# One decoder layer on one core: another order at the middle of the up pass, and finished rows closed one a pair

**Trace summary.** The page is one execution under the profiler, slowest core; times in us unless marked ns, Lnnn a source line. Parts: engine busy times, 40 slices in busy tenths (PEclk is TensorE's granted clock), DMA queues, the critical chain, the costliest instruction groups (busy, mean ns, idle before and its releaser), DMA issues. The chain is left out here.

```text
span 2894.7 us, 38797 instructions
## 1 busy us (share of the span) xinstructions
PE 2614.8 (90%) x15328; PEld 2149.3 (74%) x15328; DVE 1690.3 (58%) x2423; ACT 991.9 (34%) x1722; POOL 227.4 (8%) x338
## 2 busy tenths in 40 slices
PE   6999999997588799799499996999999999989997
PEld 4898989995355666688377875788777777768885
DVE  4646455545757766455654547555456656676666
ACT  3434343333044455333444444444421111221211
POOL 1001000001011111111200001000000000120003
PEclk7999999998689899899799998999999999989998
DMA  7554645445285454455423232423322222343222
GB/s 245 166 152 132 182 124 172 121 150 161 83 221 143 125 159 131 148 174 156 134 88 117 88 116 88 141 95 113 123 96 88 88 88 88 128 165 117 87 104 102
DMA packets 335607, 376.07 MB, mean 130 GB/s; under 512 B 41693, under 2 KB 276228, under 8 KB 327229
## 3 DMA queue, kind: packets, MB, share of 16 engines
q1 hardware_dynamic: 314300, 329.91, 36.2%
q10 hardware_dynamic: 15520, 24.52, 2.3%
q0 software_dynamic: 5616, 19.29, 2.0%
HBM read 268.36 MB, written 106.25 MB: 129 GB/s over the span
## 5 line engine op out<-in xcount | busy, mean ns | idle before, releaser
L3216 DVE TENSOR_TENSOR y<-y,mlp_ps 128x1024 f32<-128x1024 f32 x240 | 292.9, 1220 | 241.3 <-PE mlp_ps L83 241.3
L81 PE MATMUL proj_ps<-h_hi,w_in_hi 128*128 128x262 f32 x1408 | 407.5, 289 | 10.1 <-DVE h_lo L688 8.2
L82 PE MATMUL proj_ps<-h_lo,w_in_hi 128*128 128x262 f32 x1408 | 402.4, 286 | 0.0
L83 PE MATMUL proj_ps<-h_hi,w_in_lo 128*128 128x262 f32 x1408 | 401.7, 285 | 0.0
L81 PEld LDWEIGHTS proj_ps<-h_hi,w_in_hi 128*128 128x128 f32 x1408 | 268.3, 191 | 20.1 <-issue 12.3
L82 PEld LDWEIGHTS proj_ps<-h_lo,w_in_hi 128*128 128x128 f32 x1408 | 269.6, 191 | 0.0
L83 PEld LDWEIGHTS proj_ps<-h_hi,w_in_lo 128*128 128x128 f32 x1408 | 268.5, 191 | 0.0
L2682 PE MATMUL mlp_ps<-h_rest_hi,w_hi 128*128 128x512 f32 x640 | 255.0, 399 | 0.0
L2683 PE MATMUL mlp_ps<-h_rest_lo,w_hi 128*128 128x512 f32 x640 | 251.3, 393 | 0.0
L2684 PE MATMUL mlp_ps<-h_rest_hi,w_lo 128*128 128x512 f32 x640 | 251.0, 392 | 0.0
L81 PE MATMUL mlp_ps<-w_hi,h_first_hi 128*128 128x512 f32 x512 | 201.7, 394 | 8.5 <-DVE y L3216 8.0
(11 more groups left out here) (553 smaller groups left out, 5141.6 us busy)
## 6 DMA issues: line engine op xcount, KB each, us to landing
w_in_raw<-in_w_in SPq DMA_DIRECT2D x88, 512.0 KB, 4.1
w_raw<-in_w_up SPq DMA_DIRECT2D x32, 1024.0 KB, 6.1
u_scratch<-u_rows SPq DMA_DIRECT2D x32, 1024.0 KB
w_raw<-in_w_down SPq DMA_DIRECT2D x32, 1024.0 KB, 5.0
u_rows<-u_scratch SPq DMA_DIRECT2D x32, 1024.0 KB, 7.0
proj_scratch<-chunk_out ACTq DMA_DIRECT2D x88, 256.0 KB, 2.0
w_ada_cols<-in_w_ada SPq DMA_DIRECT2D x8, 2048.0 KB, 8.1
qkv<-proj_scratch SPq DMA_DIRECT2D x16, 768.0 KB, 6.7
```

Source lines behind the costliest of these rows:

```text
L81: nc.tensor.matmul(out, whi, mhi, start=first, stop=False)
L82: nc.tensor.matmul(out, whi, mlo, start=False, stop=False)
L83: return nc.tensor.matmul(out, wlo, mhi, start=False, stop=last)
L3216: v.tensor_tensor(acc, acc, ps[:, b:b + 2], ALU.add).then_inc(s_y, 1)
```

**Starting point.**

| what | value |
|---|---|
| time, median of 3 runs | 2891.24 us (2890.22 to 2892.3) |
| the profiled execution's own time | 2896.42 us |
| its span | 2894.7 us |
| TensorE matmul busy, share of the span | 2614.8 us, 90% |
| VectorE busy | 1690.3 us, 58% |
| ScalarE busy | 991.9 us, 34% |
| GpSimd busy | 227.4 us, 8% |
| mean granted TensorE clock | 0.947 |

**Task.**

```python
def rmsnorm(x, w):
    xf = x.astype(jnp.float32)
    y = xf * lax.rsqrt(jnp.mean(xf * xf, axis=-1, keepdims=True) + EPS)
    return (y * w.astype(jnp.float32)).astype(x.dtype)
...
    h = rmsnorm(x, g_pre_ffn) * (1 + scale_f) + shift_f
    y = jnp.square(jax.nn.relu(h @ w_up)) @ w_down
    x = x + gate_f * rmsnorm(y, g_post_ffn)
    return x, new_conv, new_ssm.astype(dt), new_k, new_v
```

**Patch.** The second half of the up pass begins with the group of weights that the first half ended with (order 15, 1, 0, 2, ..., 14), so pair 16 loads and splits no weights; pair 15 prepares only the activations of the second half, which go through three staging buffers (two of `u_rows` and one of `w_raw`) with two sets of block sums, and the results of pair 15 are closed between the second and the third slice of activations. At pairs 0 and 16 the weights of the next pair are split in five steps a slice, the last slice's steps interleaved with the closing of products, and the next pair's products wait for three slices and then, at their last slice, for their own step. The sample tokens' jobs move from pairs 17 and 31 to pairs 15 and 18. In the down pass the finished rows of the first half and the sample's rows are closed one a pair, in pairs 17 to 25, instead of four in pair 16, four in pair 17 and the sample's rows in pair 17.

```diff
-        JOBS = {n: (n, n) for n in range(1, NG - 1)}
-        JOBS[NG + 1] = (NG, 0)
-        JOBS[NU - 1] = (NU - 1, NG - 1)
-        job_of = {raw: j + 1 for j, (raw, _) in enumerate(JOBS.values())}
+        GROUP = list(range(NG)) + [NG - 1, 1, 0] + list(range(2, NG - 1))
+        JOBS = list(range(1, NG)) + [NG + 2]
+        job_of = {n: j + 1 for j, n in enumerate(JOBS)}
         edges = lambda n: sum(e < n for e in EDGES)
-        by_slice = lambda n: n == 0 or n - 1 in EDGES
+        by_slice = lambda n: n == 0 or (n - 1 in EDGES and n != NG)
+        NL = NU - 1
+        load_of = lambda n: n if n < NG else n - 1
+        STEP = (1, 2, 2, 3, 4, 4, 5)
...
+        h_raw = lambda H, s: wr[:, 0] if (H, s) == (1, 1) else ur[:, (1, 2, 0, 1)[s] if H == 0 else (1, 0, 2, 1)[s]]
+        h_sum = lambda H, s: wsum if H == 1 and s % 2 else tp
...
-        LATE = {(NG + 1, 7): [SAMPLE]}
-        for t in range(KD):
-            LATE.setdefault((NG + t // 4, 2 * (t % 4)), []).append(t)
+        LATE = {(NG + 1 + i, 2): j for i, j in enumerate(FINAL_ORDER[:KD + 1])}
...
 # SyncE: loads of activations
                 def load_h(H, s):
...
+                    if (H, s) == (0, 3):
+                        sp.wait_ge(s_hl, 4)
+                    elif (H, s) == (1, 0):
+                        sp.wait_ge(s_us[1], 16 * 5)
+                    elif (H, s) == (1, 1):
+                        sp.wait_ge(s_wl, wbase[NG - 1])
+                        sp.wait_ge(s_sj, job_of[NG - 2])
+                    elif (H, s) == (1, 2):
+                        sp.wait_ge(s_us[2], 16 * 5)
+                    elif (H, s) == (1, 3):
+                        sp.wait_ge(s_hl, 16 + 4)
...
                 for n in range(NU):
-                    load_w(n + 2)
+                    if n <= NG - 3:
+                        load_w(n + 2)
+                    elif n >= NG + 1:
+                        load_w(n + 1)
                     if n >= 1:
                         store_u(n - 1)
                     if n == NG - 2:
                         load_h(1, 0)
+                        load_h(1, 1)
                     if n == NG - 1:
-                        for s in range(1, 4):
-                            load_h(1, s)
+                        load_h(1, 2)
+                        load_h(1, 3)
+                        load_w(NG)
+                    if n == NG:
+                        load_w(NG + 1)
...
 # TensorE, pair(n): waits for weights
                         for kk in range(4):
+                            if by_slice(n):
+                                if kk == 0:
+                                    pe.wait_ge(s_wl, wbase[n] + 15)
+                                elif kk == 3:
+                                    pe.wait_ge(s_wl, wbase[n] + 15 + STEP[i])
+                            elif kk == 0:
+                                pe.wait_ge(s_wl, wbase[n] + STEP[i])
...
 # VectorE
-                def edge_pair(n):
-                    e = edges(n)
-                    w_sums(n + 1)
-                    for kk in range(4):
-                        if n == NG - 1:
-                            h_lo(1, kk)
-                        w_lo_slice(n + 1, kk)
...
+                def edge_before_h(n):
+                    h_lo(1, 0)
+                    h_lo(1, 1)
+                    edge_c11(n)
+                    sum_01(n, EDGE_BANK[1])
+                    sum_012(n, EDGE_BANK[2])
+                    edge_c12(n)
+                    edge_c2(n)
+                    h_lo(1, 2)
+                    h_lo(1, 3)
+
+                def edge_before_w(n):
+                    w_sums(n + 1)
+                    for kk in range(3):
+                        for step in range(5):
+                            w_lo_slice(n + 1, kk, step)
+                    w_lo_slice(n + 1, 3, 0)
+                    w_lo_slice(n + 1, 3, 1)
+                    edge_c11(n)
+                    sum_01(n, EDGE_BANK[1])
+                    w_lo_slice(n + 1, 3, 2)
+                    sum_012(n, EDGE_BANK[2])
+                    edge_c12(n)
+                    w_lo_slice(n + 1, 3, 3)
+                    edge_c2(n)
+                    w_lo_slice(n + 1, 3, 4)
...
 # VectorE, down pass
-                        for j in LATE.get((G, t), []):
-                            meansq(j)
-                            waiting.append(j)
+                        if (G, t - 4) in LATE:
+                            meansq(LATE[G, t - 4])
+                            waiting.append(LATE[G, t - 4])
```

More of the change, by code:

```diff
@@ L2534, in mlp @@
         s_wr = [sem(f"w_loaded_{q}") for q in range(2)]
-        s_hr = [sem(f"h2_loaded_{q}") for q in range(2)]
+        s_hr = [sem(f"h2_loaded_{s}") for s in range(4)]
         s_us = [sem(f"u_stored_{q}") for q in range(3)]
@@ L2581, in _, with load_w @@
             def _(sp):
[L2582 to L2595, removed]
-                    else:
-                        g = m_ % NG
-                        sp.dma_start(down_raw(m_), io["w_down"][g * 2 * P:(g + 1) * 2 * P, :].rearrange("(c p) d -> p c d", p=P)
-                                     ).then_inc(s_wr[m_ % 2], 16)
+                def load_w(l):
+                    if l == NG:
+                        sp.wait_ge(s_hl, 16 + 8)
+                    elif 2 <= l < NL + 2:
+                        n = l - 2 if l - 2 < NG else l - 1
+                        sp.wait_ge(s_wl, wbase[n + 1])
+                        if n in job_of:
+                            sp.wait_ge(s_sj, job_of[n])
+                    elif l >= NL + 2:
+                        G = l - 2 - NL
+                        sp.wait_ge(s_dl, 4 * G + 4)
+                        if G < NG:
+                            sp.wait_ge(s_sd, G + 1)
+                    if l < NL:
+                        n = l if l < NG else l + 1
+                        sp.dma_start(up_raw(n), io["w_up"][:, GROUP[n] * 2 * P:(GROUP[n] + 1) * 2 * P].rearrange("(k p) f -> p k f", p=P)
+                                     ).then_inc(s_wr[l % 2], 16)
+                    else:
+                        g = GROUP[l - NL]
+                        sp.dma_start(down_raw(l - NL), io["w_down"][g * 2 * P:(g + 1) * 2 * P, :].rearrange("(c p) d -> p c d", p=P)
+                                     ).then_inc(s_wr[l % 2], 16)
@@ L2610, in store_u @@
+                    sp.dma_start(h_raw(H, s).rearrange("p (a t) -> p a t", a=2),
+                                 io["h2T"].rearrange("p (a k) t -> p a k t", a=2)[:, :, s, H * HT:(H + 1) * HT]).then_inc(s_hr[s], 16)
                 def store_u(n):
@@ L2624, in _ @@
                 load_h(0, 1)
+                load_h(0, 2)
                 load_w(1)
-                load_h(0, 2)
                 load_h(0, 3)
@@ L2660, in _ @@
                     if G + 2 < NU:
-                        load_w(NU + G + 2)
+                        load_w(NL + G + 2)
                     for t in range(KD):
-                        for j in LATE.get((G, t), []):
+                        if (G, t) in LATE:
+                            j = LATE[G, t]
                             i = place[j]
@@ L2689, in sample_up, with sample_turn @@
                     pe.wait_ge(s_hs, 16)
-                    pe.wait_ge(s_wr[raw % 2], 16 * (raw // 2 + 1))
+                    pe.wait_ge(*w_ready(load_of(n)))
                     for kk in range(KD):
                         at = 32 * (kk % 4)
-                        last = mm(ps[at:at + 32, 7, 0:2 * P], hs[:, kk, :], up_raw(raw)[:, kk, :], start=(kk < 4), stop=(kk >= 4))
+                        last = mm(ps[at:at + 32, bank, 0:2 * P], hs[:, kk, :], up_raw(n)[:, kk, :], start=(kk < 4), stop=(kk >= 4))
                     last.then_inc(s_sj, 1)
-                def sample_turn(j, n):
+                def sample_turn(n, bank):
+                    j = job_of[n]
                     if n - 1 in EDGES:
@@ L2702, in sample_turn @@
                     for c in range(2):
-                        last = mm(ps[:, 6, c * TS:(c + 1) * TS], su[:, c * P:(c + 1) * P], k["pick"][:], start=True, stop=True)
+                        last = mm(ps[:, bank, c * TS:(c + 1) * TS], su[:, c * P:(c + 1) * P], k["pick"][:], start=True, stop=True)
                     last.then_inc(s_sp, 1)
@@ L2709, in edge_pair @@
                         if by_slice(n):
-                            pe.wait_ge(s_wl, wbase[n] + 4 * (kk + 1))
-                        else:
+                            pe.wait_ge(s_wl, wbase[n] + 5 * (kk + 1))
+                        elif n != NG:
                             pe.wait_ge(s_wl, wbase[n + 1])
@@ L2739, in edge_pair @@
                             last.then_inc(s_sl, 1)
+                        if n in job_of and kk == 0:
+                            pe.wait_ge(s_c11, n - edges(n))
+                            sample_up(n, 0)
+                        if n in job_of and kk == 2:
+                            sample_turn(n, 0)
                 def pair(n):
[L2742 to L2745, removed]
                     for i in range(7):
```

(168 more changed lines are left out.)

50 lines of the change are left out of this document (18 added, 32 removed).

**Effect.** The edit saved 2.1% of the run time.

| | before | after |
|---|---|---|
| time, median | 2890.97 us (4 runs, 2890.22 to 2892.3) | 2828.86 us (4 runs, 2828.32 to 2832.24) |
| ratio | | 0.9787, 95% interval 0.9774 to 0.9799 |
| span of the profiled execution | 2894.7 us | 2826.6 us |
| TensorE matmul busy | 2614.8 us | 2600.1 us |
| mean granted TensorE clock | 0.947 | 0.956 |

The change takes 62.1 us off the median, 17 us more than forecast and outside the range (2836 to 2862). The profiled execution of before ran 5.4 us above its median, so the two spans differ by 68.1 us, of which 3.1 us lie ahead of the up pass, in code that is the same.

What follows compares the result with a forecast made beforehand. TensorE was taken to bound the feed-forward part, so its idle or cold gaps were summed: 19.5 + 3 + 6 + 15.5 + 1 = 45 us, giving 2846 us, 8 in 10 between 2836 and 2862.

Steps and rivals of the forecast that it cites:

- The end of the up pass: Pair 31: sample's matmul waits 9.1 us for ScalarE behind a load; job moves, load still precedes last product: 6 us.
- The start of the down pass's second half: Two finished rows a pair block the load-issuing queue, 16.1 us idle in 80; one row: 14 us plus 1.5 for clock.
- The middle of the up pass: Seam between up-pass halves and the gap one pair later: terms of 19.5 and 3 us.
- the first gap: Up-pass seam: TensorE waits 19.1 us while VectorE splits activations and weights; 18 us plus 1.5 for the lower clock.
- The gap one pair later: One pair after the seam: sliced weights hold TensorE 6.3 us; starting on three of four slices wins 3 us.
- Pairs 0 and 1: Start of the up pass: pair 1 gives perhaps 1 us.
- The way to the other side: Down pass, pairs 17 to 25: late loads stall each 6 us, new seam still waits: about 2910 us; slower 0.02.

**Why the prediction had the direction right and the size wrong.**

The kernel became 62.1 us faster because three places where TensorE stood idle, and then ran partly at its lower clock, closed almost entirely. In the two traces the middle of the up pass gained 25.6 us, its last pair 13.8 us and the start of the down pass's second half 22.4 us; the first two pairs gave 3.1 us more. The forecast named the same places and the same engines, but summed them to 45 us. Four terms were too small.

- **The end of the up pass: 6 us forecast, 13.8 measured. Here a step failed.** The forecast was that the sample's job in pair 31 makes TensorE wait for ScalarE, which stands behind a load of u, and that the load, once the job is gone, would still be ahead of the last product. It overlooked that the job also delayed that load: the load of the down pass's weights may not overwrite the buffer until the sample has been multiplied with it, and the store and the load of u stand behind it in the one queue. Two runs on the kernel before separate the two effects. With ScalarE's order alone mended, pair 31 went from 33.6 to 28.5 us, near what the forecast had reckoned with. With the queue's order mended too, u was in use 13.5 us into the pair instead of 19.1 us, TensorE no longer waited for the last product, and the pair took 21.4 us, although the job was still there. Of the 13.8 us, 1.8 are the job's own matmuls, which only moved; and other traces with the old code there took 31.4 to 32.2 us, so up to 2.2 us are in doubt.
- **The start of the down pass's second half: 15.5 us forecast, 22.4 measured.** The place was right and the term was mis-sized twice. Of 16.1 us idle in 80 us only 14 were counted as won, and all went; and the lower clock was put at 1.5 us, while the trace before has 24 matmuls there that start 0.43 us apart instead of 0.23 us: 24 times 0.2 is 4.8 us. One row a pair alone, on the kernel before, gave the same three pair lengths as the whole change, 22.4 us less.
- **What made those stalls** was told as the queue's blocking alone (by two rows a pair; the kernel before closes four). Issuing the next groups' loads ahead of the rows' waits, with four rows a pair as before, gave 15.3 of the 22.4 us. The other 7.1 us stayed, with VectorE busy for the whole of pair 17 and a wait of 2.2 us for ScalarE's read of the sample's sums. The late loads were the main cause; that the crowding of VectorE made the rest is likely, but no run shows it alone.
- **The middle of the up pass: 22.5 us forecast (19.5 and 3), 25.6 measured.** For the first gap the mechanism was right, in both halves. With the results of pair 15 closed early but the weights still split there, the four pairs around the middle took 98.3 us instead of 109.5; with no weights there but the closing last, 93.2 us; with both, 84.0 us. TensorE had waited both for the splitting and for the place of the closing; the runs without weights there also had the third staging buffer, the finer steps and the moved jobs, which were not separated.
- **The gap one pair later, 3 of these 22.5 us, was read wrongly.** The forecast said that sliced weights hold TensorE for 6.3 us there. In the trace before, the last of these weights is split at 1809.15 us, while TensorE starts at 1813.26 us, with the sample's job, 0.1 us after the addition that empties the job's accumulator has ended. So 4.1 of the 6.3 us were a wait of the job for the closing of pair 16, and the change moves that job to pair 18. What is left is 1.9 us for the weights at the start of pair 17 and 1.7 us for ScalarE within it. That the term came near is luck in part. How much is owed to the moved job and how much to the finer steps, by which a product may start on three of its four slices, no run shows.

The end of that gap in the trace before (start us, us, what):

```profile
1808.39 0.76 DVE L3033 TENSOR_TENSOR w_lo<-w_sums,w_hi 128x256 fp32r<-128x256 f32 x2
...
1812.48 0.68 DVE L3093 TENSOR_TENSOR u_rows<-product_sums,mlp_ps 128x512 f32<-128x512 f32 x1
...
1813.26 1.93 PE L2693 MATMUL mlp_ps<-w_raw,h_sample 128*32 128x256 f32 x16 [6.25 <-issue]
```

- **Pairs 0 and 1: 1 us forecast, 3.1 measured.** No run tries them alone, and four of the five other traces with the old code there took 1.6 us less than this one, so about half of the 3.1 us is in doubt.
- **The way to the other side did not happen.** It was feared that a row's store, which now waits for the next row's root, would make the loads of pairs 17 to 25 late enough to stall TensorE. They are late: u for pair 20 is issued 2.2 us after pair 19 begins, and ScalarE and VectorE stand waiting for it; VectorE idles 15.8 us in all behind such loads. But the first split of that u ends at 2533.3 us, 11.4 us before pair 20 begins, and TensorE loses nothing: pairs 19 to 26 take 21.76 us each. Three accumulators lie between TensorE and VectorE, which probably hides VectorE's pauses; that was not tested. The price of about 2910 us did not follow from its own terms either: nine times 6 us added, and all gains kept but the 19.5 us of the up pass's middle, makes about 2920 us.

VectorE's splitting of u after the change, 2475 to 2680 us (count, busy us, mean ns, idle us before it): the idle time is there, on an engine that is not the bottleneck.

```profile
L3087 DVE TENSOR_TENSOR h_first_lo<-u_rows,h_first_hi 128x1024 fp32r<-128x1024 f32 x18 | 22.0, 1221 | 15.8 <-ACT h_first_hi L2936 15.8
```

**What to carry to other kernels.**

A job that holds a buffer delays everything behind the wait in the queue that refills the buffer, as the sample's job did in pair 31: before pricing the removal of a wait, follow back what issued the load it ends on, not only who stands behind the load. Price a gap with the matmuls behind it that run at the lower clock, counted from their start-to-start times, and then cut the trace at the units of work (here pairs): their lengths, beside an undisturbed one, gave each part of a trace to a tenth of a microsecond. Read the same pairs in other traces with the same code before trusting that tenth: some places repeated within 0.5 us, others moved by 2. In a closing sequence, what the busiest engine waits for should be done before work that it needs only later.

**What the runs showed of the hardware that was not expected.**

VectorE's operations of 128x1024 on two operands in SBUF take 1.2 to 1.3 us alone, but 3.0 us when GpSimd has begun an addition of 128x1024 (2.4 us) just before them. In the kernel before, all eight of GpSimd's additions in pairs 16 to 18 came 0.45 us ahead of such an operation. VectorE's additions with one operand in PSUM were untouched (mean 1209 ns in those pairs). With one row a pair GpSimd's additions fall beside VectorE's additions from PSUM and overlap the gating (y times its root and the gate's rows, L3189 and L3277) by their last 0.4 us alone; VectorE's longest operation then takes 1.5 us. Once, with the loads moved ahead, VectorE's operation on two SBUF operands began first, by 0.1 us: it took 1.21 us and GpSimd's addition 3.37. One such meeting before (start us, us, what), the gating alone first:

```profile
2552.80 1.27 DVE L3189 SCALAR_TENSOR_TENSOR y<-y,y_rrms,mlp_gate_rows 128x1024 f32<-128x1024 f32 x1
...
2555.86 2.40 POOL L3028 TENSOR_TENSOR y<-y,x_mid_in 128x1024 f32<-128x1024 f32 x1
2556.32 3.02 DVE L3189 SCALAR_TENSOR_TENSOR y<-y,y_rrms,mlp_gate_rows 128x1024 f32<-128x1024 f32 x1
```

VectorE before, 2499 to 2591 us:

```profile
L3216 DVE TENSOR_TENSOR y<-y,mlp_ps 128x1024 f32<-128x1024 f32 x16 | 19.3, 1209 | 3.9 <-PE mlp_ps L83 3.9
L3189 DVE SCALAR_TENSOR_TENSOR y<-y,y_rrms,mlp_gate_rows 128x1024 f32<-128x1024 f32 x8 | 17.1, 2142 | 0.0
L3033 DVE TENSOR_TENSOR h_first_lo<-u_rows,h_first_hi 128x1024 fp32r<-128x1024 f32 x6 | 12.7, 2116 | 5.5 <-ACT h_first_hi L2905 5.5
```

and after, 2475 to 2680 us, where the gating's mean is 1486 instead of 2142 ns:

```profile
L3307 DVE TENSOR_TENSOR y<-y,mlp_ps 128x1024 f32<-128x1024 f32 x73 | 89.0, 1219 | 44.9 <-PE mlp_ps L83 44.4
...
L3277 DVE SCALAR_TENSOR_TENSOR y<-y,y_rrms,mlp_gate_rows 128x1024 f32<-128x1024 f32 x8 | 11.9, 1486 | 0.0
```

The Trainium skill has this in "GPSIMD Engine Reference", section "Key points": GpSimd shares its SBUF interfaces with VectorE, with contention for instructions with two SBUF inputs. The trace agrees (3.0 against 1.2 us, and no change with a PSUM operand).
